# Gated attention: the second head pair's sums of squares move into the next block, and a state update moves ahead of the key exponents

**Profiler page.** How to read it: one execution, slowest core, us unless ns; L and a number is a source line. 1 busy time by engine, 2 the same in 40 slices (tenths; PEclk the granted TensorE clock), 3 DMA queues, 4 the chain that set the end, 5 groups by cost and what they waited for, 6 DMA issues and landing times. The chain is left out here.

```text
span 2058.2 us, 29111 instructions
## 1 busy us (share of the span) xinstructions
PE 2042.5 (99%) x11424; PEld 1679.4 (82%) x11424; DVE 1424.0 (69%) x2131; ACT 976.8 (47%) x1323; POOL 223.6 (11%) x391
## 2 busy tenths in 40 slices
PE   9999999999999999999999999999999999999998
PEld 8778788778777878888888888888888888888887
DVE  6687668756866688766757776766656668766477
ACT  5454544455445447655546544545433334433333
POOL 3000000000000003245301121111100000000000
PEclk9999999999999999999999999999999999999999
DMA  6143252425142525367566787776977657756664
GB/s 188 53 122 116 70 167 60 134 62 170 57 123 62 175 68 168 126 227 217 190 225 209 251 315 265 271 279 236 339 245 267 194 193 230 241 195 194 193 219 162
DMA packets 244329, 374.36 MB, mean 182 GB/s; under 512 B 18032, under 2 KB 119504, under 8 KB 244192
## 3 DMA queue, kind: packets, MB, share of 16 engines
q1 hardware_dynamic: 213536, 275.82, 41.4%
q0 software_dynamic: 30656, 96.67, 13.9%
HBM read 272.81 MB, written 99.61 MB: 181 GB/s over the span
## 5 line engine op out<-in xcount | busy, mean ns | idle before, releaser
L1781 DVE TENSOR_TENSOR w_lo<-w_b,w_hi 128x1024 fp32r<-128x1024 f32 x142 | 173.6, 1224 | 154.3 <-ACT w_hi L1748 154.0
L1748 ACT ACTIVATE w_hi<-raw 128x1024 fp32r<-128x1024 f32 x142 | 150.1, 1059 | 232.3 <-PE main L71 98.3
L1781 DVE TENSOR_TENSOR w_lo<-raw,w_hi 128x1024 fp32r<-128x1024 f32 x142 | 173.7, 1224 | 111.4 <-ACT w_hi L1748 111.2
L1748 ACT ACTIVATE w_hi<-w_b 128x1024 fp32r<-128x1024 f32 x142 | 150.0, 1057 | 157.5 <-PE aux L71 79.7
L69 PE MATMUL main<-xT_lo,w_hi 128*128 128x512 f32 x512 | 210.4, 411 | 0.0
L71 PE MATMUL main<-xT_hi,w_hi 128*128 128x512 f32 x512 | 200.1, 391 | 0.0
L70 PE MATMUL main<-xT_hi,w_lo 128*128 128x512 f32 x512 | 199.7, 390 | 0.0
L1137 DVE TENSOR_TENSOR w_lo<-raw,w_hi 128x1024 fp32r<-128x1024 f32 x114 | 138.8, 1221 | 70.9 <-ACT w_hi L811 69.2
L69 PE MATMUL main<-x_lo,w_hi 128*128 128x512 f32 x448 | 174.3, 389 | 0.2 <-ACT z L2092 0.2
L69 PE MATMUL sc<-x_lo,w_hi 128*128 128x512 f32 x448 | 174.3, 389 | 0.2 <-ACT z L2092 0.2
L70 PE MATMUL sc<-x_hi,w_lo 128*128 128x512 f32 x448 | 174.3, 389 | 0.0
(11 more groups left out here) (306 smaller groups left out, 4499.4 us busy)
## 6 DMA issues: line engine op xcount, KB each, us to landing
raw<-in_w_in_dram SPq DMA_DIRECT2D x80, 512.0 KB, 3.9
h_dram<-z SPq DMA_DIRECT2D x64, 512.0 KB, 4.0
raw<-h_dram SPq DMA_DIRECT2D x112, 256.0 KB, 2.7
w_b<-h_dram SPq DMA_DIRECT2D x112, 256.0 KB, 2.8
h_dram<-h_s SPq DMA_DIRECT2D x48, 512.0 KB, 4.0
raw<-in_w_out_dram SPq DMA_DIRECT2D x32, 512.0 KB, 3.5
raw<-in_w_ff_dram SPq DMA_DIRECT2D x32, 512.0 KB, 6.2
w_b<-in_w_ff_dram SPq DMA_DIRECT2D x32, 512.0 KB, 6.2
```

The costliest lines, as they stand in the source:

```text
L1748: act.activation(hi, slot_tile(ff, m), ACT.Copy).then_inc(ff.hi_done, 1)
L1781: dve.tensor_tensor(lo, slot_tile(ff, m), hi.bitcast(F32), ALU.subtract).then_inc(ff.lo_done, 1)
```

**Timings so far.**

- median of 3 runs: 2060.31 us (2060.28 to 2061.87)
- profiled execution, its own time: 2059.97 us
- its span: 2058.2 us
- TensorE busy: 2042.5 us, 99%
- VectorE busy: 1424.0 us, 69%
- ScalarE busy: 976.8 us, 47%
- granted TensorE clock: 0.999 of full speed

**Computes.**

```python
def rms_norm(x, g):
    y = xf * lax.rsqrt(jnp.mean(jnp.square(xf), axis=-1, keepdims=True) + RMS_EPS)
    return y * g.astype(jnp.float32)
...
def step(state, inp):            # one chunk
    b = jnp.cumsum(a_, axis=2)
    o_inter = jnp.einsum('bhck,bhkv->bhcv', q_ * jnp.exp(b), state)
    scores = jnp.einsum('bhik,bhjk,bhijk->bhij', q_, k_, decay)
    o_intra = jnp.einsum('bhij,bhjv->bhiv', scores, v_)
    state = (jnp.exp(b_last[:, :, 0, :])[..., None] * state
             + jnp.einsum('bhck,bhcv->bhkv', k_dec, v_))
    return state, o_inter + o_intra
...
o = rms_norm(o, gla_norm_g)
y_gla = o * jax.nn.silu(g)
...
return jnp.concatenate([y_gla, y_conv, y_xa], axis=-1) @ w_out
```

**Modification.** Two sums of squares of the second pair leave the end of mixer_block. The two quarters around them now stand together. The sums are put behind output pieces 0 and 2 of the next block (for the last block, behind pieces 0 and 2 of the loop that follows it). On VectorE, the state update of the first pair's last chunk moves from behind the key exponents and the gate product to ahead of both. ScalarE's program is not touched.

```diff
--- before.py
+++ after.py
@@ -56,6 +56,7 @@
 K_READY = [2, 5, 6, 8]
 ROWS_USED_B = 34
 X_BEFORE = (0, 6, 9, 13)
+NORM_PIECES = (0, 2)
 Y_TILE = [6, 7, 4, 0, 1, 5, 2, 3]
 
 
@@ -631,6 +632,8 @@
                         if piece in X_BEFORE:
                             x_transposes(X_BEFORE.index(piece))
                         output_piece(t, J_OUT_A, piece // 4, piece % 4)
+                        if piece in NORM_PIECES:
+                            mean_square(t - 1, 1, NORM_PIECES.index(piece))
                 pe.wait_ge(sc_free[0], SC_USES * t + SC_FIRST + 4)
                 pe.wait_ge(sc_free[1], SC_USES * t + SC_FIRST + 4)
                 aux_turn(t, AUX_LOW)
@@ -700,10 +703,7 @@
                         transpose_k(t, 1)
                     quarters(3)
                     attend(t, 1, c)
-                quarters(1)
-                mean_square(t, 1, 0)
-                quarters(1)
-                mean_square(t, 1, 1)
+                quarters(2)
                 assert done == 32
 
             def mem_transposes(m, banks):
@@ -771,6 +771,8 @@
                 if half == 0 and c == 0:
                     pe.wait_ge(y_ready, 8 * (NBLK - 1) + K_READY[i])
                 row_piece(NBLK, 4 * half, i, c, y_hi, y_lo, 2 * K_ORDER[i])
+                if piece in NORM_PIECES:
+                    mean_square(NBLK - 1, 1, NORM_PIECES.index(piece))
                 if piece == X_PIECES[0]:
                     pe.wait_ge(sc_free[0], SC_USES * NBLK + SC_FIRST)
                     pe.wait_ge(sc_free[1], SC_USES * NBLK + SC_FIRST)
@@ -1415,9 +1417,9 @@
                 update_state(t, 0, 2)
                 mask_scores(t, 0, 3, steps)
                 exponents_q(t, 1)
+                update_state(t, 0, 3)
                 exponents_k(t, 1)
                 silu(t, 0)
-                update_state(t, 0, 3)
                 next_split(t, J_B0)
                 decayed(t, 1)
                 next_split(t, J_G0)
```

**Outcome.** Slower: a run takes 1.1% more time than it did.

| | before | after |
|---|---|---|
| median | 2060.33 us | 2082.99 us (2082.86 to 2083.23, 4 runs) |
| ratio | | 1.0108, 95% interval 1.0091 to 1.0126 |
| span of the profiled execution | 2058.2 us | 2081.1 us |
| TensorE busy | 2042.5 us | 2050.0 us |
| TensorE waiting for the gate product, for the bank of the fourth piece | 0 | 17.4 us |

The change costs 22.7 us. Both kernels run the same number of instructions (29111), so the 22.9 us more of span are waits and slower work. Lines shift by one or two in the new kernel: the sums of squares are L588, the inverse root L900 and L902, the gate product L1256.

What follows compares the result with a forecast made beforehand. The prediction took TensorE to bound the kernel, busy for 99% of the span. It summed 2060.3 - 2.6 (small waits gone) + 18.4 (idle TensorE at four block borders) = 2076.1 us, and forecast 2076 us, range 2070 to 2081.

Steps and rivals of the forecast that it cites:

- TensorE bounds the kernel, and its waiting shows in full: Whole kernel: TensorE is busy for 99% of the span, so added or removed TensorE waiting shows almost whole in the time.
- Two small waits go, 2.6 us: Sums of squares waiting for VectorE's state update: about 0.45 us in first pair, 0.15 to 0.3 in second; four blocks.
- The fourth piece waits for a chain through ScalarE, 18.4 us in all: Block borders: late second sum delays roots, copy, sigmoid and bank-freeing product; TensorE idles 4.8 us at three, 4.0 at last.
- What comes behind the fourth piece keeps its distance from the gate product, so nothing more is lost: After the fourth output piece: work keeps its distance from VectorE's product L1254, so no further wait is expected.
- The rival: Fourth piece's bank freed without the second root's chain: only small waits go, 2057.7 us; chance of within 0.2% was 0.03.

**Why the prediction was right in its direction and too low in its size.**

2076 us was forecast, with a range of 2070 to 2081 us, and 2082.99 us were measured. The main cause of the 22.7 us is the place of the second pair's second sum of squares. In the new order it stands right ahead of the fourth output piece of the next block, whose PSUM bank comes free only at the end of a chain that begins with that sum. TensorE idles for 17.4 us in four waits, and after each of them its granted clock is at half for a while, which costs another 7.7 us. That is 25.1 us, and the two spans differ by 22.9 us; the 2.2 us between them are what is saved, and 1.9 us of that are small waits of the sums for the state update that are gone.

**TensorE bounds the kernel, and its waiting shows in full.** Right. It is busy for 99% of the span in both kernels. The changed kernel's span without its waits and without what the clock costs is 2056.0 us. With the second sum one piece earlier there are 11.9 us of waits and 3.2 us by the clock, which makes 2071.1 us, and the span is 2071.6 us. With the last gate's sigmoid ahead of the inverse roots there are 12.4 us of waits and 6.5 us by the clock, which makes 2074.9 us, and the span is 2074.4 us. With both sums behind the first piece 1.8 us of the span stay unplaced.

**Two small waits go, 2.6 us.** Right in kind, somewhat too high: the trace before has 1.9 us of such waits. With the state update moved alone the kernel took 2058.53 us, 1.75 us less than before (its interval reaches just past no change); with the sums moved alone it took 2085.21 us, 2.2 us more than with both parts (the intervals of the two overlap). In the last block's trace the first pair's sum had begun 0.70 us after the matmul ahead of it, and now begins 0.23 us after it.

**The fourth piece waits for a chain through ScalarE, 18.4 us in all.** Right as a mechanism, 1.0 us high: 4.8 us were forecast for a wait at three borders and 4.0 us at the last, and 4.58 and 3.71 us are in the trace. About 0.1 us of each is the chain, taken as 5.7 us where the piece starts after 5.60 us, and 0.1 us the sum, taken as 0.9 us where it lasts 1.03 us. The chain is the sum, two operations for the inverse root, a copy, three operations of the last gate's sigmoid, and VectorE's product that frees the bank: 5.55 us from the start of the sum, and 5.57 us before. Before, three pieces and the transposes ran under it. The gate's own tile was long complete: at the first border TensorE had gone on to the next block at 178.0, and ScalarE began the sigmoid at 186.8, because its order puts the roots first. For 2.28 us of these 8.7 us it stood idle, waiting for the second sum. The Trainium skill, in "TensorE: Matmul & The Clock Gate", section "Architectural detail: the array is 16× 32×32, not 1× 128×128", says that ScalarE and VectorE are strict first-in-first-out; the trace agrees, as ScalarE stayed idle in these 2.28 us with the sigmoid's tile ready. With the sigmoid and its product put ahead of the roots, the wait at the fourth piece was zero. That kernel still took 2074.64 us: the rest of the chain held up the transposes behind the sixth piece for 3.2 us at each of three borders, a load held up those of the last border for 2.9 us, and the clock fell at all four. With the second sum one piece earlier the waits came to 11.9 us in place of 17.4 us: 5.5 us less, for one more covering piece of 1.37 us at each of four borders.

**What comes behind the fourth piece keeps its distance from the gate product, so nothing more is lost.** This is the step that failed. No further wait of any size appeared, but the forecast priced idle TensorE time at its own length only and put the speed of the work behind it down as unchanged, without a reason. In each wait the granted clock went from 1.0 to 0.5 (2.4 to 1.2 GHz), and the matmuls behind it started 0.43 us apart, not 0.23 us, for up to 5.7 us. The same stretch of work took 7.01, 6.24, 5.61 and 5.74 us at the four borders and takes 4.22 to 4.24 us at full clock: 7.7 us together. With the sizes as measured the forecast's sum is 2060.3 - 2.2 + 17.4 + 7.7 = 2083.2 us. The Trainium skill, in the same page, section "Wait — 56ns, not 53.3ns?", gives 426.7 ns from start to start for 512 columns at the low clock and 215.7 ns at the high one; the trace agrees on the first with 427 ns, and has 227 to 231 ns for the second.

That idleness is what brings the clock down was tried directly. With useless products filling each wait (19 of 512 columns at three borders, 15 at the last), TensorE did more work, the chain was as long (5.62 us), the clock stayed at 1.0, and the kernel took 2075.71 us, 7.3 us less than the changed one. That is where the forecast of 2076 us lay: it described a kernel whose clock holds.

**The rival**, that the fourth piece's bank comes free without the chain and the kernel takes 2057.7 us, did not hold: TensorE waited for the bank at all four borders, and only putting the sigmoid and its product ahead of the roots took these waits away.

**What to carry to other kernels.**

When a short product is put off to save a small wait of TensorE, follow what its reader does next in its own order: a product that takes 1.0 us can stand at the head of a chain of 5.6 us that ends in a bank which TensorE needs three pieces later. Price a new idle stretch of TensorE twice, once for its length and once for the slower matmuls behind it; here each wait of 4.58 us cost 1.4 to 2.8 us more. Once the first wait of such a chain is taken away, look for the next reader of the same chain before expecting the whole wait back.

**What the runs showed of the hardware.**

- The clock can fall after the wait is over. With waits of 3.20 us it fell at about 189.0 us at the first border, when the next piece had been running since 187.75.
- Whether it falls is not fixed by the wait's length alone. With four waits of 4.58 or 3.71 us it fell four times. With three waits of 3.20 us and one of 2.33 us it fell at two of the four borders. With both sums behind the first piece it fell behind two of three waits of 1.86 us (with 0.78 us of waiting some microseconds ahead of each) and not at the last border, where the wait was 0.99 us; the runs of that kernel spread from 2067.9 to 2072.5 us. With the last gate ahead of the roots, three waits of 3.17 us and one of 2.93 us were followed by four falls. Each count is from the one profiled execution of its kernel. What decides it was not found.
- Useless matmuls in the four waits made the kernel 7.3 us faster than leaving TensorE idle there (2075.71 us against 2082.99 us).
